# First attention summed by parts over differences of the values; first output projection as one fp32 product

## The chip, the cores and the metric

The kernel runs on the eight cores of one Trainium2 chip, every core on its own 128 tokens. The metric is the device time of one execution in microseconds (us), that of the slowest core. Nothing is exchanged between cores: each core is given the 1024 tokens that end with its own (zeros ahead of the sequence) and computes keys and values for all of them.

## What is computed

One token mixer, then two more layers. The change touches the first mixer only, and there the stick-breaking attention and the output projection:

```python
z = einsum('bqhd,bkhd->bhqk', qb, kb) * scale
log_beta = log_sigmoid(z)
log_1m_beta = where(mask, log_sigmoid(-z), 0.0)          # mask: key before query
cum = cumsum(log_1m_beta, axis=-1)
a = where(mask, exp(log_beta + cum[..., -1:] - cum), 0)  # weight of each key
y_sb = einsum('bhqk,bkhd->bqhd', a, vb) * silu(sb_gate)
mixed = concatenate([y_pool, y_sb, y_mem])
x = x + einsum('bse,ed->bsd', mixed, w_out)
```

So the weight of key s is a_s = beta_s x M_(s+1), where M_s is the product of (1 - beta) over the keys from s up to the query. As beta_s M_(s+1) = M_(s+1) - M_s, the sum over a_s v_s can also be written over M_s (v_(s-1) - v_s), plus one term at the end of the range.

## The kernel before, in words

**Order of the work.** Five engines run lists of instructions written out by hand, tied by semaphores: PE (matmul), ACT, DVE, POOL, and SP, which issues all DMAs from one queue. An instruction that waits holds up everything behind it on its engine. The stages on PE are: values of eight token blocks (L2103), token norms and keys and queries of the first pair of heads, sixteen attention units u = 0 to 15 (the loop `for u in range(UNITS)` of each engine), the output projection `out1`, the convolution layer's 32 blocks, its output, and the last layer.

**Halves.** Most products are made as three matmuls of a shorter float type (fp32r): high half x high, high x low, low x high (`project`, L1786 to L1788). The high half of a 512 KB weight block is an ACT copy (`copy_hi`, L649), the low half a subtraction, on POOL mostly (`weight_lo`, L455) and on DVE for two blocks (L1159). Some products are plain fp32 matmuls, which the trace lists as two PE instructions each: the scores (L1814), the sums (L1798), and the last layer's projections (L2188, L2203).

**One attention unit** handles two heads, 128 queries and 512 keys (384 in the units with `first_col(u)` = 128, one in four). PE writes both heads' scores (`scores`). ACT turns each head's scores into 1 - beta and beta with two sigmoids (`betas`, L661, L662). DVE makes the running product with a scan per head (`products`, L1185), in even units also a small copy of where the next one goes on (L1189), and multiplies product by beta per head (`key_weights`, L1196). PE transposes the result in four pieces (`turn`, L1830); ACT and DVE split it into halves (`weights_hi` L669, `weights_low` L1203); PE multiplies with the values (`attend`, L1843). On DVE the order in unit u is `weights_low(u, 0)`, `products(u + 1)`, `weights_low(u, 1)`, `key_weights(u + 1)`, with the work called `beside(u, ...)` between them: projections, gates, the memory attention, the halo (two tokens ahead, `halo_weights` L1248 and L1249, `halo_values` L1883). PE, ACT and POOL have `beside` lists as well.

**Values.** PE leaves each block of values in a PSUM bank (v0 to v7). ACT scales by the token's norm and writes the high half (L824), DVE the low half (L1390). Then ACT does the token norms and the halves of the weights of the second pair of heads (K1, Q1), whose low halves POOL makes behind two memsets that wait for the first queries' projection (L555 to L562).

**Output projection.** The mixed features lie in `ybuf` (eight chunks). ACT copies each chunk to its high half (`mixed_hi`, L803), POOL subtracts (`mixed_lo`, L507). `out1(c)` runs 24 matmuls of 258 columns for each of eight blocks c; for c = 0 to 3 the first three chunks come early, among the last steps of the memory attention.

```python
def key_weights(u):
    c0 = first_col(u)
    for h in range(2):
        wait(ve, "a_turned", 2 * (u - 1) + h + 1)
        ve.tensor_tensor(at_keys[:, h, c0:], ps[:, Z_BANK + h, c0:], mq[:, u % 2, h, c0 + 1:], ALU.mult)
```

## Time and profile before

| | |
|---|---|
| Time before, median of 3 runs | 518.56 us (517.03 to 518.72) |
| The profiled execution's own time | 523.33 us |
| Its span on the slowest core (core 2), which the page shows | 521.5 us |
| Spans of the eight cores | 509.2 to 521.5 us |
| PE, DVE, ACT, POOL busy share of the span | 91%, 50%, 49%, 42% |

How to read it: an engine's timeline has a row for each instruction, or for several alike (x4): when it began, how long it took, the line of the code, output and input tiles, and in brackets how long the engine had been idle before it and what ended the idle time. Matmuls overlap, so a single row's duration is longer than the distance to the next one. A table by windows has the stretch, its length, the busy time of PE, of its weight loads (PEld), of DVE, ACT and POOL with their counts, the granted clock of PE as a share of full speed, the busy share of the DMA engines, and GB/s. The chain of waits is the work that ended last, followed back from the last instruction; there the durations add up to the span.

### The profile page before, as it was taken

The page shows a single profiled execution, that of the slowest core. Times are in us where ns is not written, and L with a number is a line of the kernel's source. Part 1 is how long each engine was busy: PE and PEld are TensorE (multiplying, and loading weights), DVE is VectorE, ACT ScalarE, POOL GpSimd, SP SyncE. Part 2 cuts the span into 40 slices and gives each one's busy share as a digit, 9 for nine tenths or more (in the row PEclk, how much of TensorE's full clock was granted, in tenths as well). Part 3 has the DMA queues.
Part 4 walks back from the last instruction along what each step waited for, and adds up shares of the span by engine and source line. Part 5 has one row for each costly group of instructions (what it writes and reads, how often), then busy time and mean ns, then how long its engine had stood idle before and what let it go on. Part 6 is the DMA issues. An engine that isn't in the chain of part 4 may idle for free.

```text
span 521.5 us, 7541 instructions; the slowest of 8 cores (509.2 to 521.5 us)
## 1 busy us (share of the span) xinstructions
PE 477.2 (91%) x2938; PEld 417.2 (80%) x2938; DVE 261.9 (50%) x454; ACT 255.9 (49%) x459; POOL 217.1 (42%) x136
## 2 busy tenths in 40 slices
PE   1999979999978978997678999999999999998997
PEld 1888766877867767986567999999999998777776
DVE  2992143675649775868857244334334321334331
ACT  4853303545448775693596485344434642234520
POOL 0030031322227254253949594987888730002200
PEclk9999998999998988978788889899999988889999
DMA  7940310202053032215121264455555599742001
GB/s 194 284 141 0 103 60 0 82 7 75 3 200 127 11 112 82 82 6 198 40 80 43 52 232 162 162 173 192 177 188 181 193 292 342 277 162 80 2 0 41
DMA packets 21891, 63.05 MB, mean 121 GB/s; under 512 B 2912, under 2 KB 7648, under 8 KB 21856
## 3 DMA queue, kind: packets, MB, share of 16 engines
q1 hardware_dynamic: 21856, 62.57, 37.1%
q8 instruction: 24, 0.39, 0.3%
q14 instruction: 11, 0.09, 0.0%
HBM read 62.04 MB, written 0.52 MB: 120 GB/s over the span
## 4 chain that ended last, share of the span: by engine, by line
PE 52%; DVE 4%; ACT 4%; issue 2%; POOL 1%; DVEq 0%; ACTq 0%
PE ps L1786 10%; PE ps L1787 10%; PE ps L1788 10%; PE ps L2203 8%; PE ps L2188 3%; PE ps L2272 1%; PE ps L1843 1%; PE ps L1814 1%; PE ps L1830 1%; PE ps L1883 1%; PE ps L2247 1%; PE ps L1798 1%; DVE weights_a L1159 1%; PE ps L2251 1%; PE ps L2261 1%
## 5 line engine op out<-in xcount | busy, mean ns | idle before, releaser
L455 POOL TENSOR_TENSOR weights_a<-weights_in_a,weights_a 128x1024 fp32r<-128x1024 f32 x52 | 124.9, 2417 | 108.6 <-ACT weights_a L649 108.3
L1787 PE MATMUL ps<-xl,weights_a 128*128 128x258 f32 (+3 forms) x408 | 124.7, 306 | 0.0
L1786 PE MATMUL ps<-xh,weights_a 128*128 128x258 f32 (+3 forms) x280 | 91.8, 328 | 4.9 <-POOL weights_a L455 3.9
L1788 PE MATMUL ps<-xh,weights_a 128*128 128x258 f32 (+3 forms) x280 | 88.2, 315 | 0.0
L1787 PEld LDWEIGHTS ps<-xl,weights_a 128*128 128x128 f32 x408 | 81.9, 201 | 1.5
L649 ACT ACTIVATE weights_a<-weights_in_a 128x1024 fp32r<-128x1024 f32 x54 | 56.7, 1056 | 34.2 <-DMA weights_in_a<-in_w 34.2
L1786 PEld LDWEIGHTS ps<-xh,weights_a 128*128 128x128 f32 x280 | 57.2, 204 | 14.5 <-issue 8.4
L1788 PEld LDWEIGHTS ps<-xh,weights_a 128*128 128x128 f32 x280 | 57.1, 204 | 2.1
L1786 PE MATMUL ps<-xl,weights_a 128*128 128x258 f32 (+1 forms) x176 | 50.5, 287 | 0.0
L1788 PE MATMUL ps<-xl,weights_a 128*128 128x258 f32 (+1 forms) x176 | 50.3, 286 | 0.0
L2103 PE MATMUL ps<-weights_a,xh 128*128 128x512 f32 x128 | 34.8, 403 | 11.0 <-ACT weights_a L809 11.0
L1185 DVE TENSOR_TENSOR_SCAN mq<-mq,ps 128x512 f32<-128x512 f32 (+1 forms) x32 | 37.1, 1199 | 13.7 <-ACT ps L662 13.2
L1203 DVE TENSOR_TENSOR split_a<-ps,split_a 128x512 fp32r<-128x512 f32 (+1 forms) x32 | 20.9, 654 | 44.6 <-ACT split_a L669 44.3
L455 POOL TENSOR_TENSOR weights_b<-weights_in_b,weights_b 128x1024 fp32r<-128x1024 f32 x16 | 39.1, 2461 | 4.6 <-ACT weights_b L649 4.6
L2103 PEld LDWEIGHTS ps<-weights_a,xh 128*128 128x128 f32 x128 | 24.7, 194 | 16.1 <-ACT weights_a L809 10.9
L546 POOL TENSOR_TENSOR st<-st,sm 128x1024 f32<-128x1024 f32 x4 | 7.6, 1893 | 66.9 <-DVE sm L1719 66.9
L1788 PEld LDWEIGHTS ps<-xl,weights_a 128*128 128x128 f32 x176 | 34.6, 197 | 0.0
L1786 PEld LDWEIGHTS ps<-xl,weights_a 128*128 128x128 f32 x176 | 34.3, 195 | 0.0
L669 ACT ACTIVATE split_a<-ps 128x512 fp32r<-128x512 f32 (+1 forms) x32 | 18.1, 566 | 31.0 <-PE ps L1830 30.8
L1787 PE MATMUL ps<-xl,weights_b 128*128 128x256 f32 (+1 forms) x112 | 32.1, 286 | 0.0
L1830 PE MATMUL ps<-cst,at_keys 128*128 128x128 f32 x120 | 21.8, 309 | 9.2 <-DVE split_a L1203 8.8
L1843 PE MATMUL ps<-split_a,vst 128*128 128x256 f32 x120 | 22.8, 312 | 3.0 <-DVE split_a L1203 3.0
(288 smaller groups left out, 1029.2 us busy)
## 6 DMA issues: line engine op xcount, KB each, us to landing
weights_in_a<-in_w SPq DMA_DIRECT2D x70, 512.0 KB, 3.7
weights_in_b<-in_w SPq DMA_DIRECT2D x20, 512.0 KB, 3.7
xin<-in_x SPq DMA_DIRECT2D x8, 512.0 KB, 8.9
weights_in_c<-in_w SPq DMA_DIRECT2D x8, 512.0 KB, 7.5
weights_in_a<-in_w SPq DMA_DIRECT2D x16, 128.0 KB, 7.4
xs<-in_x SPq DMA_DIRECT2D x1, 1032.0 KB, 9.5
weights_in_e<-in_w SPq DMA_DIRECT2D x2, 512.0 KB, 15.1
xw<-in_mem SPq DMA_DIRECT2D x2, 512.0 KB, 7.3
```

Of the source, the lines that this page charges most:

```text
L455: pool.tensor_tensor(wlo[s][:, :, :], wraw[s][:, :, :], whf[s][:, :, :], ALU.subtract).then_inc(sig(f"w_lo{s}"), 1)
L649: weight_hi(sc, lambda o, i: sc.activation(o, i, ACT.Copy), b)
L669: sc.activation(split_a[h][:, c0 // P:, 0, :], ps[:, TURN_BANK, c0:].rearrange("p (b q) -> p b q", q=P), ACT.Copy).then_inc(sig("a_hi"), 1)
L1185: ve.tensor_tensor_scan(m, m, ps[:, Z_BANK + h, c0:][:, ::-1], mq[:, u % 2, h, HALF:], ALU.mult, ALU.bypass).then_inc(sig("product"), 1)
L1203: ve.tensor_tensor(split_a[h][:, c0 // P:, 1, :], ps[:, TURN_BANK, c0:].rearrange("p (b q) -> p b q", q=P), split_a[h].bitcast(F32)[:, c0 ...
L1786: pe.matmul(dst, whi[s][:, k, :], a, start=(n == 0), stop=False)
L1787: pe.matmul(dst, whi[s][:, k, :], z, start=False, stop=False)
L1788: ins = pe.matmul(dst, wlo[s][:, k, :], a, start=False, stop=(n == KC - 1))
L1830: ins = pe.transpose(ps[:, TURN_BANK, c:c + P], at_keys[:, h, c:c + P], ident)
L1843: ins = pe.matmul(ps[:, VALUE_BANK, 2 * P * h:2 * P * h + 2 * P], vst[:, 2 * p + h, j, :], split_a[h][:, c // P, :, :].rearrange("p s q -> ...
L2103: return pe.matmul(bank(use), x[:, k, P * j:P * j + P], values[w][:, :, k, :], start=start, stop=stop)
L2203: ins = pe.matmul(bank(use, slice(0, 2 * P)), tokens[:, k, :], raw[s][:, :, k, :], start=(k == 0 and not adds), stop=(k == KC - 1), skip_g ...
```

## The change

**Attention.** ACT makes one sigmoid per head, 1 - beta. The scan reads it from PSUM and writes the running product M to `mq`; PE transposes M itself. `key_weights`, the second sigmoid and the small copy are gone. The values are replaced by differences, the value one token before minus the token's own. For that ACT writes the scaled values to `vtok` (`values_out`), twelve DMAs on SP's queue (`values_back`, three for two blocks: 112 rows, 15 rows, one row) bring them back one token later into `vback`, DVE subtracts in PSUM (`values_step`), and ACT and DVE split as before. The units with 384 keys get one more matmul per head for the term at the end (`behind`), the halo two more small ones for each of eight. The halo loses its second sigmoid and its multiplication.

**Output projection.** `out1` is one plain fp32 matmul per chunk, from the weights as they were loaded and from `ybuf`. The halves of its eight weight blocks and of the mixed chunks are gone from ACT, POOL and DVE.

**Order.** The first three `values_back` stand ahead of the loads of K1 and Q1 on SP's queue, the fourth between those and the other loads. POOL makes the low halves of K1 and Q1 ahead of its wait for the first queries and its memset.

```diff
@@ -391,6 +399,18 @@
                                  wall[B_V[p]][:, 2 * P * q:2 * P * q + 2 * P]).then_inc(sig(f"v_in{q}"), 16)
+            def values_back(n):
+                j = 2 * n
+                dst = vback[n // 2][:, j % 4:j % 4 + 2, :]
+                sy.wait_ge(sig("v_out"), j + 2)
+                for a, z in ((1, 113), (113, P)):
+                    sy.dma_start(dst[a:z], vtok[a - 1:z - 1, j:j + 2, :]).then_inc(sig(f"v_back{n}"), 16)
+                if n:
+                    sy.dma_start(dst[0:1], vtok[P - 1:P, j - 1:j + 1, :]).then_inc(sig(f"v_back{n}"), 16)
+                else:
+                    sy.dma_start(dst[0:1, 1:2], vtok[P - 1:P, 0:1, :]).then_inc(sig(f"v_back{n}"), 16)
             sy.dma_start(vec[:, :], vecs).then_inc(sig("vec_in"), 16)
...
@@ -408,7 +428,12 @@
             sy.dma_start(pcnt[:, :, :], cnt).then_inc(sig("cnt_in"), 16)
-            for b in STAGE1[0:8]:
+            for n in range(3):
+                values_back(n)
+            for b in STAGE1[0:2]:
+                weights(b)
+            values_back(3)
+            for b in STAGE1[2:8]:
                 weights(b)
...
@@ -549,16 +559,14 @@
                 pool.memset(hq[n][:, :], 0.0).then_inc(sig("hq_zero"), 1)
+            pool.memset(vback[0][0:1, 0, :], 0.0).then_inc(sig("v_first"), 1)
             weight_lo(B_K[0])
             weight_lo(B_Q[0])
-            pool.wait_ge(*marked("acc_done"))
-            pool.memset(mq[:, 0, :, HALF:], 1.0).then_inc(sig("one_ready"), 1)
+            weight_lo(B_K[1])
+            weight_lo(B_Q[1])
             block_used(pool, B_K[0])
             block_used(pool, B_Q[0])
             pool.memset(h_m[:, :], 1.0).then_inc(sig("halo_clear"), 1)
-            pool.memset(h_a[:, :], 0.0).then_inc(sig("halo_clear"), 1)
-            weight_lo(B_K[1])
-            weight_lo(B_Q[1])
             for u in range(UNITS):
...
@@ -658,8 +654,7 @@
                     z = ps[:, Z_BANK + h, c0:]
-                    sc.activation(mq[:, u % 2, h, c0:HALF], z, ACT.Sigmoid, scale=-0.125)
-                    sc.activation(z, z, ACT.Sigmoid, scale=0.125).then_inc(sig("beta_ready"), 1)
+                    sc.activation(z, z, ACT.Sigmoid, scale=-0.125).then_inc(sig("beta_ready"), 1)
             def weights_hi(u, h):
...
@@ -819,10 +793,14 @@
                     .then_inc(sig("sq_ready"), 1)
+            def values_out(j):
+                ready(sc, f"v{j}")
+                sc.activation(vtok[:, j, :], bank(f"v{j}"), ACT.Copy, scale=rtok[:, j, 0:1]).then_inc(sig("v_out"), 1)
             def values_hi(j):
-                ready(sc, f"v{j}")
+                sc.wait_ge(sig("v_step"), j + 1)
                 sc.activation(vst[:, :, j, 0:64], bank(f"v{j}").rearrange("p (n d) -> p n d", d=64),
-                              ACT.Copy, scale=rtok[:, j, 0:1]).then_inc(sig("v_hi"), 1)
+                              ACT.Copy).then_inc(sig("v_hi"), 1)
             def token_norm(a):
...
@@ -848,14 +826,20 @@
             sc.wait_ge(sig("rtok_ready"), 1)
-            for j in range(7):
+            for j in range(6):
+                values_out(j)
+            values_hi(0)
+            values_hi(1)
+            values_out(6)
+            for j in range(2, 6):
                 values_hi(j)
+            values_out(7)
+            values_hi(6)
             token_norm(0)
             token_norm(1)
             values_hi(7)
             copy_hi(B_K[1])
             copy_hi(B_Q[1])
-            sc.wait_ge(sig("one_ready"), 1)
             betas(0)
...
@@ -1180,21 +1148,17 @@
                 for h in range(2):
-                    m = mq[:, u % 2, h, c0:HALF][:, ::-1]
+                    z = ps[:, Z_BANK + h, c0:][:, ::-1]
                     ve.wait_ge(sig("beta_ready"), 2 * u + h + 1)
-                    ve.tensor_tensor_scan(m, m, ps[:, Z_BANK + h, c0:][:, ::-1], mq[:, u % 2, h, HALF:], ALU.mult,
-                                          ALU.bypass).then_inc(sig("product"), 1)
-                ve.wait_ge(sig("product"), 2 * u + 2)
-                if u % 2 == 0:
-                    link(ve.tensor_copy(mq[:, 1, :, HALF:], mq[:, 0, :, c0:c0 + 1]))
-            def key_weights(u):
-                c0 = first_col(u)
-                for h in range(2):
-                    wait(ve, "a_turned", 2 * (u - 1) + h + 1)
-                    ve.tensor_tensor(at_keys[:, h, c0:], ps[:, Z_BANK + h, c0:], mq[:, u % 2, h, c0 + 1:], ALU.mult)\
-                        .then_inc(sig("a_ready"), 1)
+                    wait(ve, "a_turned", 2 * (u - 2) + h + 1)
+                    if u % 2 == 0:
+                        start = ones[:, 0:1]
+                    else:
+                        ve.wait_ge(sig("product"), 2 * (u - 1) + h + 1)
+                        start = mq[:, 0, h, first_col(u - 1):first_col(u - 1) + 1]
+                    ve.tensor_tensor_scan(mq[:, u % 2, h, c0:][:, ::-1], z, cst[:, c0:HALF], start, ALU.mult, ALU.bypass)\
+                        .then_inc(sig("product"), 1)
             def weights_low(u, h):
...
@@ -1385,12 +1348,19 @@
                 ve.tensor_tensor(acc[:, :], acc[:, :], xsq[k % 2][:, :], ALU.add).then_inc(sig("sq_used"), 1)
+            def values_step(j):
+                y = bank(f"v{j}")
+                if j == 0:
+                    ve.wait_ge(sig("v_first"), 1)
+                ve.wait_ge(sig(f"v_back{j // 2}"), 48)
+                ve.wait_ge(sig("v_out"), j + 1)
+                ve.scalar_tensor_tensor(y, y, rtok[:, j, 1:2], vback[j // 4][:, j % 4, :], ALU.mult, ALU.add).then_inc(sig("v_step"), 1)
             def values_lo(j):
                 ve.wait_ge(sig("v_hi"), j + 1)
-                freed(ve.scalar_tensor_tensor(vst[:, :, j, 64:128],
-                                              bank(f"v{j}").rearrange("p (n d) -> p n d", d=64),
-                                              rtok[:, j, 0:1], vst.bitcast(F32)[:, :, j, 0:64],
-                                              ALU.mult, ALU.subtract), f"v{j}")
+                freed(ve.tensor_tensor(vst[:, :, j, 64:128], bank(f"v{j}").rearrange("p (n d) -> p n d", d=64),
+                                       vst.bitcast(F32)[:, :, j, 0:64], ALU.subtract), f"v{j}")
             ve.wait_ge(sig("vec_in"), 16)
...
@@ -1415,8 +1387,17 @@
             ve.wait_ge(sig("hq_zero"), 2)
-            for j in range(7):
-                values_lo(j)
+            ve.wait_ge(sig("rtok_ready"), 1)
+            ve.tensor_scalar(rtok[:, 0:7, 1], rtok[:, 0:7, 0], -1.0, None, ALU.mult)
+            link(ve.scalar_tensor_tensor(rtok[:, 7, 1:2], late[:, P - 1:], rtok[:, 7, 0:1], rtok[:, 7, 0:1], ALU.mult,
+                                         ALU.subtract))
+            values_step(0)
+            for j in range(1, 7):
+                values_step(j)
+                values_lo(j - 1)
+            values_lo(6)
+            values_step(7)
             ve.wait_ge(sig("r_ready"), 1)
...
@@ -1843,6 +1819,12 @@
                                     start=(half + h + n == 0), stop=(half == 1 and c == HALF - P), skip_group_check=True)
+                if c0:
+                    ins = pe.matmul(ps[:, VALUE_BANK, 2 * P * h:2 * P * h + 2 * P], vst[:, 2 * p + h, BLOCKS - 1, :],
+                                    behind[:, :, :].rearrange("p s q -> p (s q)"), start=False, stop=False,
+                                    skip_group_check=True)
                 ins.then_inc(sig("av_done"), 1)
...
@@ -1879,9 +1861,10 @@
                     e = 8 * (p // 2) + 4 * (p % 2) + 2 * h
-                    for j in range(6):
-                        ins = pe.matmul(bank("ha", slice(4 * n, 4 * n + 4)), vst[:, n, j, :], h_split[:, j, :, e:e + 2],
-                                        start=(n + j == 0), stop=(j == 5), skip_group_check=True)
+                    for j in range(BLOCKS):
+                        a = h_split[:, j, :, e:e + 2] if j < 6 else behind[:, :, 0:2]
+                        ins = pe.matmul(bank("ha", slice(4 * n, 4 * n + 4)), vst[:, n, j, :], a,
+                                        start=(n + j == 0), stop=(j == BLOCKS - 1), skip_group_check=True)
                 if last == 8:
...
@@ -1962,8 +1945,24 @@
             def out1(c, first=0, last=KC):
-                project(B_OUT1 + c, f"o{c}", *parts(xh, X_MIX_HI, X_MIX_LO, W), first, last,
-                        chunks=("mix_lo", 0) if c == 0 else None, order=MIX_ORDER)
+                b, use = B_OUT1 + c, f"o{c}"
+                s = SLOT[b]
+                for n in range(first, last):
+                    k = MIX_ORDER[n]
+                    if n == 0:
+                        pe.wait_ge(sig(f"w_in{s}"), 16 * SLOT_TURN[b])
+                        open_bank(use)
+                    if c == 0:
+                        if k < 2:
+                            emptied(pe, f"pm{k}")
+                        elif k < 2 + PAIRS:
+                            pe.wait_ge(sig("y_mixed"), k - 1)
+                        else:
+                            pe.wait_ge(sig("m_mixed"), k - 5)
+                    ins = pe.matmul(bank(use, slice(0, W)), wraw[s][:, k, :], ybuf[:, k, :], start=(n == 0),
+                                    stop=(n == KC - 1))
+                if last == KC:
+                    filled(ins, use)
             def beside(u, at):
...
@@ -612,31 +618,21 @@
                     pooling(0)
-                    mixed_lo(2)
-                    halo_lo()
                     pooling(1)
...
-            weight_lo(B_OUT1 + 3)
-            mixed_lo(3)
-            mixed_lo(4)
             memory_gate(0)
-            mixed_lo(5)
             attention_gate(3)
-            mixed_lo(6)
             memory_gate(1)
-            mixed_lo(7)
-            for b in range(B_OUT1 + 5, SPLIT):
+            for b in range(B_CONV, SPLIT):
                 weight_lo(b)
...
```

## Rows read from the trace of the kernel before

**Rows 1.** PE's timeline, stalls of 70 to 290: start, us, engine, line, tiles, [idle before <-releaser]

```profile
77.88 0.80 PE L1786 MATMUL ps<-xh,weights_a 128*128 128x512 f32 x1 [3.90 <-POOL weights_a L455]
...
168.71 1.08 PE L1830 MATMUL ps<-cst,at_keys 128*128 128x128 f32 x4 [2.14 <-DVE split_a L1203]
...
194.17 1.09 PE L1830 MATMUL ps<-cst,at_keys 128*128 128x128 f32 x4 [3.76 <-DVE split_a L1203]
...
239.50 0.36 PE L1919 MATMUL ps<-mkh,xl 128*128 128x256 f32 x1 [3.52 <-issue]
...
253.17 0.39 PE L1919 MATMUL ps<-mkh,xl 128*128 128x256 f32 x1 [2.09 <-DVE xw L1242]
...
269.96 0.62 PE L1843 MATMUL ps<-split_a,vst 128*128 128x256 f32 x3 [2.97 <-DVE split_a L1203]
...
287.25 0.30 PE L1940 MATMUL ps<-xl,mvs 128*128 128x128 f32 x1 [2.05 <-DVE xl L1353]
```

**Rows 2.** DVE's timeline: one row of each kind of work that goes

```profile
185.60 1.28 DVE L1196 TENSOR_TENSOR at_keys<-ps,mq 128x512 f32<-128x512 f32 x2
...
189.94 2.93 DVE L1249 TENSOR_TENSOR h_a<-h_a,h_m 128x768 f32<-128x768 f32 x1
...
247.28 2.27 DVE L1189 COPY mq<-mq 128x2 f32<-128x2 f32 x1
...
283.45 3.05 DVE L1159 TENSOR_TENSOR weights_a<-weights_in_a,weights_a 128x1024 fp32r<-128x1024 f32 x1
```

**Rows 3.** groups of ACT by line and form, second sigmoid: busy us, mean ns

```profile
L662 ACT ACTIVATE ps<-ps 128x512 f32<-128x512 f32 x24 | 14.4, 601 | 0.0
```

**Rows 4.** windows of core 2: busy per engine, granted clock of PE, DMA share, GB/s

```profile
75.00:84.00 9.00, 6.12 (x16) 3.47 (x17) 2.84 (x2) 0.52 (x1) 5.15 (x3) 0.62 0.00 0
...
155.00:168.00 13.00, 11.55 (x73) 10.03 (x73) 12.88 (x17) 11.33 (x26) 9.95 (x9) 0.87 0.29 92
...
192.00:201.00 9.00, 6.83 (x39) 6.86 (x40) 7.42 (x13) 2.89 (x5) 5.81 (x6) 0.62 0.15 39
...
306.00:342.00 36.00, 36.00 (x280) 35.94 (x279) 15.18 (x36) 19.85 (x33) 28.25 (x13) 0.87 0.50 168
```

**Rows 5.** timelines of SP, ACT, DVE, POOL, 48 to 80: values and first weight halves

```profile
48.01 3.58 ACT L824 ACTIVATE vst<-ps,rtok 128x512 fp32r<-128x512 f32 x6
...
64.06 1.06 ACT L649 ACTIVATE weights_a<-weights_in_a 128x1024 fp32r<-128x1024 f32 x1 [1.53 <-DMA weights_in_a<-in_w]
...
48.80 4.04 DVE L1390 SCALAR_TENSOR_TENSOR vst<-ps,rtok,vst 128x512 fp32r<-128x512 f32 x6 [9.96 <-ACT vst L824]
...
58.50 2.79 SPq L369 DMA_DIRECT2D weights_in_a<-in_w  x4
...
75.49 4.66 POOL L455 TENSOR_TENSOR weights_a<-weights_in_a,weights_a 128x1024 fp32r<-128x1024 f32 x2
```

**Rows 6.** DMA issues by line: KB each, median us from issue to landing

```profile
weights_in_a<-in_w SPq DMA_DIRECT2D x70, 512.0 KB, 3.7
...
xin<-in_x SPq DMA_DIRECT2D x8, 512.0 KB, 8.9
```

**Rows 7.** the chain that ended last: start, us, engine, tile, line, instructions

```profile
218.68 2.58 PE ps L1883 x24
...
221.25 0.58 PE ps L1843 x4
...
446.23 4.20 PE ps L2203 x16
...
511.94 6.92 PE ps L2203 x32
```

**Rows 8.** PE's timeline: 48 half-word matmuls lie between these two starts

```profile
306.95 0.30 PE L1786 MATMUL ps<-xh,weights_a 128*128 128x258 f32 x1
...
313.36 0.30 PE L1786 MATMUL ps<-xl,weights_a 128*128 128x258 f32 x1
```

**Rows 9.** windows of core 0, the same die: columns as in rows 4

```profile
306.00:342.00 36.00, 36.00 (x301) 35.94 (x300) 16.02 (x39) 22.58 (x37) 29.50 (x14) 1.00 0.56 185
```

102 lines of the change are left out of this document (26 added, 76 removed).

## The prediction, made before the change was run

> **What bounds the kernel now.** I read the page first: PE is busy 91% of the span and every other engine half of it or less, so a saved microsecond of ACT or DVE counts only where PE stands still for it. So the second view is PE's timeline, for the gaps. The reader should see that between 70 and 290 us PE stops again and again for 2 to 4 us, and that the releaser is mostly DVE [rows 1]. The third view is DVE's: in the 13 us ahead of the gap at 168.71 DVE is busy 12.88 us [rows 4], and ahead of the gap at 194.17 it runs a pair of key weights, the halo and the halo's multiplication almost without a pause [rows 2]. There the attention is bound by DVE, elsewhere by PE. The fourth view is the granted clock. After the gaps it falls to the lower of its two levels, 1.2 in place of 2.4 GHz, for a part of the stretch: the mean over 75 to 84 is 0.62, over 192 to 201 again 0.62 [rows 4]. So a gap costs about twice what the timeline says. From 306 us on PE has no gap; there only PE's own work counts, at a clock of 0.87 on core 2 [rows 4].
>
> **A: values and the first weight halves.** Before, PE stops 3.90 us at 77.88 for POOL's low half of K1 [rows 1], which POOL began at 75.49 only [rows 5] because two memsets and the wait for the first queries stood ahead of it. Now it waits for ACT's high half alone, but ACT gets there later, through the shift. That chain from 48.0, when ACT starts on the values: two outputs 1.2 (3.58 / 6 each); three DMA issues, so two more at 0.70 (2.79 / 4), 1.4 [rows 5]; landing 3.7, the median of a 512 KB load [rows 6]; six DVE steps and five low halves at 0.67 (4.04 / 6), 7.4; output 7, 0.6; issues and landing of the fourth pair 5.1; a step and a high half 1.3; four norm instructions 2.4 and a high half 0.6; the copy of K1 1.06; its low half 2.33 (4.66 / 2) [rows 5]. Sum 27.1: ready at 75.1 instead of 77.88. PE is there at 73.98, so a wait of 1.1 is left and 2.8 are gained. PE was busy 6.12 us of 75 to 84 at 0.62 [rows 4]; at full clock that is up to 6.12 x 0.38 = 2.3 less, and I take half. Together -4.0. The trace has no DMA from SBUF to SBUF. Its bounds: nothing waits any more, -3.9 - 2.3 = -6.2; or both landings take 8.9, as the token loads in a full queue did [rows 6], 10.4 later, +7.6. The 3.7 is nearer: the size is the same and the queue is empty then. Behind SP's new waits stand the loads of K1 and Q1, which wait for the last block of values anyway, and of K2 and Q2, which are pushed back some 4 us and are first used in attention unit 0, long after. Behind ACT's new waits stand the norms, counted above, and `betas(0)`, which waits for PE's scores. On DVE `key_read(0, 0)` stands behind the last step, and still precedes the queries.
>
> **B: the gaps in the attention.** Removed on DVE: 32 key weights at 0.64 (1.28 a pair), the copies, of which one takes 2.27, the halo's 2.93, two low halves, one of 3.05 [rows 2]. Removed on ACT: 32 sigmoids at 0.60 [rows 3], so 1.2 in a unit. Gap by gap [rows 1]: 168.71, DVE full, one pair less, -1.3 of 2.14; 194.17, a pair and the halo's 2.93 are 4.2, all of 3.76; 239.50, where the memory keys come late on DVE behind a loaded ACT, -1.2 of 3.52; 253.17, behind the copy and two pairs, all of 2.09; 269.96, where ACT is late with exponentials, -1.2 of 2.97; 287.25, the low half of 3.05 stood right ahead of what PE waits for, all of 2.05. Sum -11.6. What is late next is ACT: at 239.50 and 269.96 table loads, copies and exponentials stay, so more than half of both gaps stays. Where PE has no gap, the shorter chain is worth nothing. Bounds: only the gaps whose immediate cause is deleted (253.17 and 287.25), -4.1; all six, -16.5.
>
> **C: the clock after these gaps.** The stretch 192 to 201 had 6.83 us of PE work at 0.62 [rows 4], so a gap that closes gives back up to 2.6. Three close (194.17, 253.17, 287.25): 0 to -7.8. I take half, -4.0, since small gaps stay near all three.
>
> **D: added matmuls.** The end term is 8 matmuls like those of `attend` at 0.145 (0.58 / 4), 1.2; the halo gets 16 at 0.108 (2.58 / 24), 1.7 [rows 7]. Together +2.9, all on PE.
>
> **E: the output projection.** Before, 192 matmuls of 258 columns. At full clock one takes 36 / 301 = 0.120 [rows 9], at the throttled one (313.36 - 306.95) / 48 = 0.1335 [rows 8]. The plain fp32 matmul of 256 columns takes 4.20 / 8 = 0.525 where the clock was throttled and 6.92 / 16 = 0.4325 at full speed [rows 7]; for 258 columns 0.529 and 0.436. So 64 x (0.436 - 0.359) = +4.9 at full clock, 64 x (0.529 - 0.4005) = +8.2 throttled. One fp32 matmul replaces three and is still dearer. The work saved on ACT, POOL and DVE is hidden after 290 us, where PE has no gap; ahead of that it is in B. I take +6.5, since core 2 was throttled for part of that stretch only: 0.87 over 306 to 342 [rows 4], while core 0 of the same die ran those 36 us at 1.00 [rows 9]. The Trainium skill speaks against the change here: "TensorE: Matmul & The Clock Gate", Part 1, says that once three cores of a die run dense matmuls a current limiter takes the whole die to 13/16 of the clock and holds it while the load lasts, so all-core matmuls are to be budgeted at that rate. By the page E would be +8.2 and the time 1.7 later; core 0 does not bear it out.
>
> **Sum.** -4.0 - 11.6 - 4.0 + 2.9 + 6.5 = -10.2. The profiled execution took 523.33, so 513.1 in it. It was 4.77 slower than the median, 518.56, so 508.4 there.
>
> **Rivals.** *PE stays the bound (slower).* The freed time on DVE and ACT only uncovers the next late thing, while D and E are paid in full. Place: `out1`, where PE has no gap to pay from. A -2.8, B -4.1, C 0, D +2.9, E +8.2: +4.2, 522.8. It decides once A, B and C together bring less than the 9.4 to 11.1 of D and E. For it: at 239.50 and 269.96 ACT is next in line. Against it: DVE is saturated ahead of two of the largest gaps, and the work that goes is exactly there.
>
> *The clock comes back too.* With the gaps gone PE stays at its upper level: A -6.2, B -11.6, C -7.8, D +2.9, E +4.9: -17.8, 500.8. For it: both stretches of 0.62 follow a gap of almost 4 us. Against it: gaps of 2 us and more stay.
>
> *The shift is slow.* Both landings at 8.9: A +7.6 in place of -4.0, the rest as forecast: +1.4, 520.0. The wait for POOL gives way to one for `vback`. For it: nothing in the trace shows such a transfer, and twelve DMAs queue with four weight loads. Against it: the DMA engines are idle at 48 us.
>
> **How the numbers follow.** The forecast's case has 0.46, the clock's 0.24, PE as the bound 0.17, the slow shift 0.08; 0.05 is for what I don't see. About 0.3% (1.6 us) is what a measurement of this kernel can tell from no change. Faster holds nearly all of the first two and a part of the rest, 0.74; the same 0.08; slower 0.18. The range runs from below the clock's case, 494, past the slow shift to the slower case, 522.5; the forecast's own range is 503 to 514.
>
> **What would show it.** After: in A the wait at `project` for POOL shrinks from 3.9 to about 1; if the first values step waits over 5 us for `vback` after the first output, A is wrong. In B the gaps at 194, 253 and 287 vanish and those at 239 and 270 stay with ACT ahead of them; if the total of PE's idle time between 84 and 290 falls by less than 5 us, B is wrong. C: clock near 1.00 after where those gaps were. E: the projection shows 128 plain fp32 instructions and takes 28 to 34 us; if a matmul there takes less than 0.36, it gains instead of losing. The prediction as a whole is wrong if the stretch up to the projection's start does not shrink by at least 10 us.

## The result, and the profile after

| | before | after |
|---|---|---|
| Time, median | 518.2 us (517.03 to 518.72, 4 runs) | 497.51 us (495.99 to 500.42, 4 runs) |
| Ratio, 95% interval | | 0.961, 0.9555 to 0.9666 |
| The profiled execution, span of its slowest core | 523.33 us, 521.5 | 500.42 us, 498.6 |

The change takes off 20.7 us. The forecast was 10.2: the direction was right, the size half of what came. In some executions the cores of one die ran at a lower granted clock throughout; the comparisons leave them out, and where few others were left the experiments below are compared by the **middle span**, the median span over all cores at the usual clock. It is 512.5 us for the kernel before (272 cores) and 492.2 for the change (148 cores), 20.3 apart; in four sets of runs the change had 492.9, 492.2, 492.4 and 491.6.

The page of the changed kernel, engines and the clock of the 40 slices (12.5 us each):

```profile
PE 467.3 (94%) x2898; PEld 409.0 (82%) x2898; DVE 242.2 (49%) x423; ACT 233.3 (47%) x414; POOL 196.5 (39%) x120
PE   1999998999999998996979999999999999998997
PEclk9999997999999998858889999999999999999999
```

PE has a larger share of a shorter span, and from the 22nd slice on the clock shows no digit below 9. The waits of PE on core 2, "line <- releaser: us in total, times, longest":

```profile
PE ps L1902 <- issue: 3.8, 1, 3.8
PE ps L1761 <- POOL weights_a L480: 3.2, 1, 3.2
PE ps L1913 <- POOL xw L551: 2.7, 1, 2.7
PE ps L1805 <- DVE split_a L1167: 2.1, 3, 1.4
...
PE ps L1882 <- DVE h_split L1220: 1.9, 1, 1.9
PE ps L1761 <- DVE xw L1206: 0.7, 1, 0.7
```

Against [rows 1]: the wait for POOL ahead of K1 is still there (3.90, now 3.2). The gap for `issue` is there (3.52, now 3.8). Of gaps ahead of a turn the kernel before had three, 8.8 us in all; [rows 1] shows two of them, the third (2.87) is this one:

```profile
154.90 0.87 PE L1830 MATMUL ps<-cst,at_keys 128*128 128x128 f32 x3 [2.87 <-DVE split_a L1203]
```

They have become three of at most 1.4. Those of 253, 270 and 287 are gone; new is one of 2.7 for POOL, ahead of the turn of the memory's weights, where there was one of 0.28. The windows of core 2, with PE's busy time and the granted clock, against [rows 4]:

```profile
74.00:84.00 10.00, 7.17 (x19) 4.36 (x20) 6.72 (x6) 3.66 (x5) 5.34 (x3) 0.66 0.00 0
...
268.00:299.00 31.00, 31.00 (x158) 27.30 (x157) 12.82 (x34) 14.60 (x32) 11.49 (x7) 1.00 0.44 136
299.00:414.00 115.00, 114.89 (x964) 114.64 (x963) 42.74 (x98) 55.73 (x81) 85.92 (x36) 1.00 0.61 195
203.00:224.00 21.00, 21.00 (x115) 18.45 (x114) 5.78 (x9) 12.61 (x20) 3.64 (x3) 0.67 0.12 38
```

The projection (268 to 299) and the convolution behind it run at 1.00 on the core that was at 0.87 in [rows 4]. Inside 74 to 84 the lower level is still there, as before, and inside 203 to 224, where PE was busy for all 21 us. Three shorter stretches at the lower level are left besides, behind the gaps of 1.9 (for `h_split`), 3.8 and 2.7 us:

```profile
196.00:198.00 2.00, 2.00 (x11) 2.00 (x10) 2.00 (x4) 1.11 (x2) 0.00 (x0) 0.50 0.00 0
233.00:239.00 6.00, 5.20 (x20) 3.89 (x20) 4.13 (x7) 0.60 (x1) 0.00 (x0) 0.50 0.48 192
257.00:260.00 3.00, 3.00 (x16) 3.00 (x15) 1.57 (x7) 1.87 (x4) 1.98 (x3) 0.50 0.00 0
```

**By stage.** I cut every core's PE records at the first `turn` and the end of the last `attend`. Idle is the stretch less the union of the records; clock is the sum over the records of their time x (1 - granted clock). Medians of the eight cores of one profile, in us (the change has two profiles on two chips; the second is that of c0 below):

| stretch | before: length, idle, clock | after | after, second profile |
|---|---|---|---|
| to the first turn | 78.6, 4.3, 2.8 | 74.4, 1.7, 0.9 | 73.7, 1.6, 0.0 |
| attention | 191.5, 22.7, 17.5 | 175.5, 11.8, 8.5 | 177.7, 12.1, 10.8 |
| projection to the end | 235.5, 4.2, 12.2 | 228.7, 2.5, 0.0 | 228.4, 2.5, 0.0 |

The third row of before needs care. Its 12.2 us are mostly the stretches at 0.81 of that one execution: three other kernels that keep the halves or the attention of before (e1, e2, e5 below) took 228.4 to 229.2 us there, with a clock cost of 0 to 2.5. So this part did not become faster; that one execution stood 4.77 us above the median. With e5's idle time (4.7) and clock (1.7) in the third row, idle time falls from 31.7 to 16.0 and 16.2 us and the clock cost from 22.0 to 9.4 and 10.8. **So closed gaps gave some 15.6 us and the clock 11.2 to 12.6**; matmul work added some 5.5 (D and E below). By these medians that makes 21 to 23 us for the 20.3 measured. The mean granted clock of whole executions, 0.953 before and 0.979 after (medians over the cores counted above), gives more, 24.1 and 10.3 us, but it counts idle time inside the low stretches too.

### The profile page after: what moved, and what is told of

The parts are those of the page before. It is cut to its first block, busy times and chain, and to the rows that moved or that the text cites. A ratio compares the mean times of both kernels' runs of the same rounds, so it can differ in the third digit from the quotient of the medians.

```text
span 498.6 us, 7403 instructions; the slowest of 8 cores (485.4 to 498.6 us)
## 1 busy us (share of the span) xinstructions
PE 467.3 (94%) x2898; PEld 409.0 (82%) x2898; DVE 242.2 (49%) x423; ACT 233.3 (47%) x414; POOL 196.5 (39%) x120
## 4 chain that ended last, share of the span: by engine, by line
PE 71%; DVE 7%; ACT 6%; issue 5%; DMA 4%; POOL 4%; SPq 2%; DVEq 0%; POOLq 0%; ACTq 0%
PE ps L1761 11%; PE ps L1762 11%; PE ps L1763 11%; PE ps L2201 8%; PE ps L2102 7%; PE ps L1962 6%; DMA weights_in_a<-in_w 3%; PE ps L1866 2%; PE ps L1819 2%; PE ps L1789 2%; DMA vback<-vtok 2%; POOL weights_a L480 2%; PE ps L1805 2%; PE ps L2186 1%; PE ps L2270 1%
## 5 line engine op out<-in xcount | busy, mean ns | idle before, releaser
L480 POOL TENSOR_TENSOR weights_a<-weights_in_a,weights_a 128x1024 fp32r<-128x1024 f32 x48 | 115.8, 2424 | 141.4 <-ACT weights_a L645 140.9
L1762 PE MATMUL ps<-xl,weights_a 128*128 128x258 f32 (+3 forms) x408 | 121.7, 298 | 0.0
L1762 PEld LDWEIGHTS ps<-xl,weights_a 128*128 128x128 f32 x408 | 78.5, 192 | 1.5
L1761 PE MATMUL ps<-xh,weights_a 128*128 128x258 f32 (+3 forms) x232 | 74.9, 323 | 4.6 <-POOL weights_a L480 3.2
L1763 PE MATMUL ps<-xh,weights_a 128*128 128x258 f32 (+3 forms) x232 | 71.9, 310 | 0.0
L645 ACT ACTIVATE weights_a<-weights_in_a 128x1024 fp32r<-128x1024 f32 x48 | 50.3, 1055 | 32.4 <-DMA weights_in_a<-in_w 32.2
L1761 PEld LDWEIGHTS ps<-xh,weights_a 128*128 128x128 f32 x232 | 45.0, 194 | 13.3 <-issue 8.3
L1761 PE MATMUL ps<-xl,weights_a 128*128 128x258 f32 (+1 forms) x176 | 50.0, 284 | 0.0
L1763 PE MATMUL ps<-xl,weights_a 128*128 128x258 f32 (+1 forms) x176 | 49.5, 281 | 0.0
L1167 DVE TENSOR_TENSOR split_a<-ps,split_a 128x512 fp32r<-128x512 f32 (+1 forms) x32 | 20.9, 655 | 55.2 <-ACT split_a L664 55.1
L1763 PEld LDWEIGHTS ps<-xh,weights_a 128*128 128x128 f32 x232 | 44.7, 193 | 2.2
L480 POOL TENSOR_TENSOR weights_b<-weights_in_b,weights_b 128x1024 fp32r<-128x1024 f32 x14 | 33.4, 2393 | 6.0 <-ACT weights_b L645 5.9
L1763 PEld LDWEIGHTS ps<-xl,weights_a 128*128 128x128 f32 x176 | 33.6, 191 | 0.0
L1761 PEld LDWEIGHTS ps<-xl,weights_a 128*128 128x128 f32 x176 | 33.2, 189 | 0.0
L1762 PE MATMUL ps<-xl,weights_b 128*128 128x256 f32 (+1 forms) x112 | 31.5, 281 | 0.0
L1761 PE MATMUL ps<-xl,weights_b 128*128 128x256 f32 (+1 forms) x80 | 22.8, 285 | 0.0
L1763 PE MATMUL ps<-xl,weights_b 128*128 128x256 f32 (+1 forms) x80 | 22.5, 281 | 0.0
## 6 DMA issues: line engine op xcount, KB each, us to landing
weights_in_a<-in_w SPq DMA_DIRECT2D x70, 512.0 KB, 4.3
weights_in_b<-in_w SPq DMA_DIRECT2D x20, 512.0 KB, 4.4
xin<-in_x SPq DMA_DIRECT2D x8, 512.0 KB, 9.8
weights_in_c<-in_w SPq DMA_DIRECT2D x8, 512.0 KB, 9.0
weights_in_e<-in_w SPq DMA_DIRECT2D x2, 512.0 KB, 13.8
```

What stands on the lines that cost most here:

```text
L480: pool.tensor_tensor(wlo[s][:, :, :], wraw[s][:, :, :], whf[s][:, :, :], ALU.subtract).then_inc(sig(f"w_lo{s}"), 1)
L645: weight_hi(sc, lambda o, i: sc.activation(o, i, ACT.Copy), b)
L1167: ve.tensor_tensor(split_a[h][:, c0 // P:, 1, :], ps[:, TURN_BANK, c0:].rearrange("p (b q) -> p b q", q=P), split_a[h].bitcast(F32)[:, c0 ...
L1761: pe.matmul(dst, whi[s][:, k, :], a, start=(n == 0), stop=False)
L1762: pe.matmul(dst, whi[s][:, k, :], z, start=False, stop=False)
L1763: ins = pe.matmul(dst, wlo[s][:, k, :], a, start=False, stop=(n == KC - 1))
```

## The experiments

Each kernel is the change, or the kernel before, with one thing altered. Gains and losses are by middle span; with the few executions of each kernel, 1 to 2 us of such a difference are open (the four sets of the change lie 1.3 apart).

**Projection alone (e1), all but the projection (e2).** e1 is the kernel before with `out1` in plain fp32; e2 is the change with the halves.

```diff
-                project(B_OUT1 + c, f"o{c}", *parts(xh, X_MIX_HI, X_MIX_LO, W), first, last, ...)
+                    ins = pe.matmul(bank(use, slice(0, W)), wraw[s][:, k, :], ybuf[:, k, :], ...)
```

> The kernel before with the new output projection alone (plain fp32, no halves of its weights and of the mixed chunks); attention and values as before. Theory (the gain is the attention's, through gaps that close and the clock that comes back after them): PE pays 4.9 to 8.2 us for dearer matmuls and saves the gap of 2.05 at 287, its half clock (up to 2.6) and a part of the 2.97 at 270, as ACT, POOL and DVE lose the halves there: between -1 and +4 us against before. Rival (the gain is the projection's: the halves on ACT, POOL and DVE held the end of the attention, and fp32 matmuls leave PE unthrottled): 6 us or more faster.

> The change without its projection: attention by parts, the shift, POOL's new order, but the projection in halves as before. Theory: nearly all of the gain, 15 to 20 us faster than before, with the gap near 287 still there. Rival (the gain is the projection's): at most 8 us faster. If the two parts add up, this gain and that of the projection alone give the whole 20.7.

Measured: e1 518.73 us, ratio 1.0005 (0.9976 to 1.0035), middle span 512.0 against 512.5. e2 503.03 us, ratio 0.9673 (0.9573 to 0.9774), middle span 496.6. Both theories held. The projection is worth 4.4 inside the change and nothing alone, and the two parts give 0.5 + 15.9 of the 20.3. Where the 4.4 lie is open: e2's profile, of an execution with a middle span of 493.6, took 229.2 us from the projection on, 0.5 to 0.8 more than the change. Why it costs nothing alone is seen with e5, which has the halves. The first and last matmuls of the projection and the one that follows, core 2, the change first, then e5:

```profile
267.43 0.38 PE L1962 MATMUL ps<-ybuf,weights_in_a 128*128 128x258 f32 x1
...
298.23 0.81 PE L1962 MATMUL ps<-ybuf,weights_in_a 128*128 128x258 f32 x3
298.69 0.47 PE L1761 MATMUL ps<-xl,weights_a 128*128 128x258 f32 x1
```

```profile
272.15 0.28 PE L1786 MATMUL ps<-xh,weights_a 128*128 128x258 f32 x1
...
278.56 0.30 PE L1940 MATMUL ps<-xl,mvs 128*128 128x128 f32 x1 [2.05 <-DVE xl L1353]
...
303.58 0.28 PE L1786 MATMUL ps<-xl,weights_a 128*128 128x258 f32 x1
```

Both stretches last 31.3 to 31.4 us. The 128 plain records have 28.0 us of it to themselves, the 192 of the halves 24.5: 3.5 more work. The gap of 2.05 us, and the clock of 0.74 over the 6.6 us from there (278.4 to 285 in e5's windows), come back.

**POOL's order alone (e5).** The kernel before, with POOL making the low halves of K1 and Q1 ahead of its memsets and waits.

```diff
+            weight_lo(B_K[1])
+            weight_lo(B_Q[1])
             block_used(pool, B_K[0])
...
-            weight_lo(B_K[1])
-            weight_lo(B_Q[1])
```

> The kernel before with one thing changed: POOL makes the low halves of K1 and Q1 ahead of its wait for the first queries and its memsets. No shift. Theory: the low half of K1 is ready near 68, so the gap of 3.90 at 77.88 goes and with it the half clock over 76 to 83 (up to 2.3): 4 to 6 us faster than before. Rival (the next late thing is the first scores' sigmoids, so PE only waits later): at most 2 us faster.

Measured: 511.89 us, ratio 0.9854 (0.9778 to 0.9929), middle span 505.6. The stretch to the first turn is 72.0 us on a middle core in place of 78.6: idle 4.3 to 0.4, clock 2.8 to 0. A gap of 3.9 us cost 6.6 there, 6.9 in the whole span, more than the theory gave it. Two calls that only move are worth a third of the change's gain, without any shift. The change has the same order and the shift ahead of it, and wins 4.2 to 4.9 there.

**Parts of the attention's work put back (e3, e4, e6, e12, e13, e9).** In all of them the results of what is put back are used by nobody.

```diff
# e3: key weights on VectorE, TensorE waits for them
+                    ve.tensor_tensor(at_keys[:, h, c0:], ps[:, Z_BANK + h, c0:], mq[:, u % 2, h, c0:], ALU.mult)
# e4: second sigmoid on ScalarE
+                    sc.activation(at_keys[:, h, c0:], z, ACT.Sigmoid, scale=0.125)
# e6: halo's multiplication on VectorE
+                ve.tensor_tensor(h_a[:, :], h_m[:, 0:3 * 256], h_m[:, 1:], ALU.mult).then_inc(sig("halo_a"), 1)
# e12: small copy on VectorE
+                    link(ve.tensor_copy(kept[:, :, :], mq[:, 0, :, c0:c0 + 1]))
# e13: e3 and e4; e9: all four
```

In e13 and e9 the second sigmoid goes into the product's buffer, and so it waits for the key weights and the turn of two units before; ScalarE's idle time ahead of it is 4.9 us in e4 and e13 and 5.5 in e9, so these waits add little.

> The changed kernel with the 32 multiplications of product by weight put back on DVE in their old place, with PE waiting for them as before; their results are not used. Theory (DVE was the bound at the gaps): DVE gets back 20 us of work in the attention, gaps of 1 to 4 us with DVE as the releaser come back near 168 and 194, and half clock after them: 6 to 14 us slower than the changed kernel. Rival (ACT's second sigmoid, or the shorter chain at units where nothing is saturated, made the gain): less than 3 us slower.

> The changed kernel with ScalarE making the second sigmoid of each head again (32 of 0.6 us, results unused), in front of the one that is used. Theory (a part alone is mostly hidden, as VectorE's key weights were): 1 to 3 us slower than the change, the gaps at the memory scores and at unit 13 each 0.5 to 1.2 longer, no new one over 2 us. Rival (the sigmoid stands in the chain from the scores to the scan, 16 times, and so is the larger part of B): idle time in the attention from 12 to 17 or more, 5 to 10 us slower than the change.

> The changed kernel with the 2.9 us multiplication of the halo back on VectorE behind the scan (its result is used by nobody; the high half of the halo waits for it as before). Theory (each gap of TensorE costs its idle time and about as much again in clock): the gap that went at unit 9's turn comes back with 2 to 3 us, and behind it 3.4 to 6.8 us at the lower clock, 1.7 to 3.4 lost: 3 to 6 us slower than the change, 501 to 505. Rival (VectorE is so free now that the 2.9 us are hidden, and the gain came from the shorter chain of the key weights alone): 0 to 1 us, no new gap.

> The changed kernel with only the small copy in every second unit back on VectorE (two elements in each row, behind both scans, with the wait for it; eight of them, one read 2.27 us beside GpSimd). Theory (the slack is used up jointly): hidden alone, 0 to 2 us slower than the change, no gap over 2 us that the change does not have. Rival (the copy is what made VectorE late, since it waits for the scans and blocks the queue): the gaps of 3.8 at unit 9's turn or of 2.1 at the memory scores come back, 6 to 10 us slower.

> The changed kernel with key weights on VectorE and the second sigmoid on ScalarE both back, without the copy and the halo's product. Theory (the two lie in one chain from scores over sigmoid, scan and key weights to the turn, so their delays add up in each unit and pass the slack): idle time in the attention 17 to 21, attention 186 to 191, 9 to 13 us slower than the change. Rival (the copy carries the rest): the sum of the two alone, attention 181 to 184, 4 to 6 us slower.

> The changed kernel with all the attention work that the change took from VectorE and ScalarE put back beside it, results unused: 32 key weights (TensorE waits for them), the small copy in every second unit, the halo's multiplication, and the second sigmoid in front of the first. The values by parts, the order of GpSimd and the plain projection stay. Theory (B as it was priced: the sum of this work set the gaps, each part alone is hidden by the slack that the others left): the gaps of 3.8 at unit 9's turn, 1.2 and 2.1 at the memory scores and 3 to 4 at unit 13 come back; idle time in the attention from 12 to 19 to 22 us, time lost to the clock from 9 to 10 to 14 to 17; 10 to 15 us slower than the change, 507 to 512. Rival (the gaps went because of the projection's halves, which were also split among ScalarE, GpSimd and VectorE in units 10 to 15): idle below 15, 2 to 5 us slower than the change.

| put back | middle span (cores) | against 492.2 |
|---|---|---|
| e6 halo's multiplication | 492.6 (30) | +0.4 |
| e12 small copy | 495.2 (18) | +3.0 |
| e4 second sigmoid | 496.2 (26) | +4.0 |
| e3 key weights | 497.2 (34) | +5.0 |
| e13 key weights and sigmoid | 501.1 (22) | +8.9 |
| e9 all four | 509.6 (24) | +17.4 |

e9 took 517.12 and 518.23 us, about what the kernel before takes. Its PE waits on core 4:

```profile
PE ps L1829 <- DVE split_a L1186: 6.5, 3, 3.8
PE ps L1843 <- DVE split_a L1186: 4.7, 2, 4.1
PE ps L1926 <- DVE xw L1225: 3.3, 2, 2.1
PE ps L1926 <- issue: 3.3, 1, 3.3
```

The gaps of 3.76, 2.09 and 2.97 of [rows 1] are back (3.8 at unit 9's turn, 2.1, 4.1). The attention of a middle core of e5 (work of before), the change (its second profile), e13 and e9, one window each, columns as above:

```profile
81.30:272.30 191.00, 168.92 (x1040) 143.12 (x1041) 135.75 (x211) 116.22 (x220) 86.65 (x67) 0.90 0.23 75
```

```profile
82.50:260.00 177.50, 166.01 (x1064) 141.74 (x1063) 109.46 (x170) 96.39 (x178) 78.73 (x61) 0.93 0.25 81
```

```profile
81.70:267.10 185.40, 170.21 (x1064) 144.62 (x1063) 127.12 (x201) 110.29 (x208) 79.08 (x61) 0.92 0.24 78
```

```profile
81.90:274.60 192.70, 171.83 (x1064) 145.58 (x1063) 131.93 (x209) 110.55 (x208) 79.55 (x61) 0.90 0.23 75
```

The change and e9 issue the same 1064 matmuls, yet PE is busy 5.8 us longer in e9: the same work at a lower clock. Stretch less busy is 11.5 us in the change and 20.9 in e9. So 9.4 us of gaps came with 5.8 us of clock. That the work put back sets the gaps holds; at 17.4 us it cost more than the 10 to 15 expected. What fell are the claims on single parts. e3 (5.0), e4 (4.0) and e12 (3.0) came out between theory and rival: 6 to 14 or under 3, 1 to 3 or 5 to 10, 0 to 2 or 6 to 10. e6's theory said 3 to 6 us; the multiplication is hidden, and only a gap of 0.9 us shows. e13's theory said that key weights and sigmoid use up a slack together; they cost the sum of the two (9.0), just under its 9 to 13. The four alone make 12.4, together 17.4; with the 1 to 2 us that each difference leaves open, the 5.0 between them are certain in sign more than in size. A part of them can be seen: the gap of 3.8 at unit 9's turn is in none of e3, e4, e6 and e12 and only 0.8 in e13, and in e9 VectorE makes the multiplication of 2.93 us just ahead of it. 0.84 + 2.93 is e9's 3.75: what is nearly hidden alone is paid in full once key weights and sigmoid have used the slack.

**The halo's narrow matmuls (e11, e8).** e11 leaves the end term of the halo out of the computation, 16 matmuls of four columns; e8 keeps them all and puts steps of a projection between the heads.

```diff
# e11
-                    for j in range(BLOCKS):
+                    for j in range(6):
# e8
-                    halo_values(1, 5)
+                    for n in range(1, 5):
+                        halo_values(n, n + 1)
+                        own(B_PV[1], "pv1", n - 1, n, U0)
```

> The changed kernel without the end term of the halo: the 16 four-column matmuls of the two last blocks of values are left out. It prices the larger part of D, and the clock there. Theory (the stretch at half clock from 203 to 217 us is tied to the run of 64 such matmuls): 16 fewer take 1.7 us at the full clock and 3.4 at half, and the stretch shrinks from 10 to 14 us to 7 to 10; 2.5 to 5 us faster than the change. Rival (the stretch is tied to the gap of 1.9 us ahead of it): its start and length stay, 1.7 to 3.4 us faster by the matmuls alone.

> The changed kernel with the 56 four-column matmuls of units 11's second and third place no longer in two runs of 32 and 24, but eight at a time with a step of the second pooled projection (three matmuls of 272 columns) between them; the same instructions in all. Theory (the clock falls to the lower level in that stretch because of the run of narrow matmuls, where TensorE has no gap): the 10 to 14 us at 0.5 seen at 203 to 217 us shrink, 3 to 6 us faster than the change. Rival (the clock there follows the gap of 1.9 us ahead of the memory keys' sum, 13 us earlier): the stretch stays, and since unit 12 has less to do beside its chain, 0 to 2 us slower.

The groups of these matmuls, core 2, "xcount | busy, mean ns", for the change and for e11:

```profile
L1866 PE MATMUL ps<-h_split,vst 128*128 128x4 f32 x48 | 9.5, 313 | 0.0
L1866 PE MATMUL ps<-behind,vst 128*128 128x4 f32 x16 | 4.1, 328 | 0.0
```

```profile
L1866 PE MATMUL ps<-h_split,vst 128*128 128x4 f32 x48 | 6.4, 264 | 0.0
```

Two such groups overlap, so their times don't add up. The distances do, core 2 of the change:

```profile
206.37 0.73 PE L1866 MATMUL ps<-h_split,vst 128*128 128x4 f32 x6
206.96 0.36 PE L1866 MATMUL ps<-behind,vst 128*128 128x4 f32 x2
...
209.74 1.42 PE L1866 MATMUL ps<-h_split,vst 128*128 128x4 f32 x6
211.02 0.57 PE L1866 MATMUL ps<-behind,vst 128*128 128x4 f32 x2
211.44 1.42 PE L1866 MATMUL ps<-h_split,vst 128*128 128x4 f32 x6
```

The first eight take 0.81 us, 0.10 each ([rows 7] had 0.108). From 209.74 eight take 1.70, 0.21 each, at the lower level. That is the window of 203 to 224 with clock 0.67 and no idle time. The kernel before has the stretch too, behind its 48 such matmuls and again without a gap: 224 to 230, shown below under C. By the profile's clock it lasts 6.8 to 10.2 us on the eight cores before, 10.2 to 13.7 with the change's 64, and 6.8 to 10.2 again in e11, which has 48; the gap of 1.9 us ahead stays in all three. e11 has a middle span of 489.4, 2.8 below the change; in its attention PE's records less their clock cost fall from 154.5 to 152.8 us, 1.7 as priced, and the clock cost from 8.5 to 10.8 to 6.8. e11's theory holds. e8's theory fell: with the heads spread the middle span is 496.5, 4.3 longer (its rival said 0 to 2), the clock cost of the attention 12.9 and its idle time 13.9. The low stretch covered the spread matmuls too and lasted 13.7 to 20.5 us, and unit 12 had less to hide its chain. So the stretch goes with these matmuls, but the cure isn't to spread them.

**A better version (e7, e14, e15), and one that was not (e10).** ScalarE makes the high halves of K1 and Q1 while it waits for the shifted values:

```diff
             values_out(7)
+            copy_hi(B_K[1])
+            copy_hi(B_Q[1])
             values_hi(6)
...
             values_hi(7)
-            copy_hi(B_K[1])
-            copy_hi(B_Q[1])
             betas(0)
# e10 besides:
                 if here == (13, 1):
+                    memory_scores(0)
+                    memory_scores(1)
                     memory_scores(2)
```

> The changed kernel with ScalarE making the high halves of K1 and Q1 right behind the last values output, while it waits for the shifted values, and no longer behind the norms. Theory (the shift's landing sets K1's low half, and the gap there costs idle time and clock): the wait for GpSimd of 0.5 to 3.2 us ahead of K1 vanishes on all cores, the 0.5 clock at 76 us too, the first turn comes at 81 to 83 us on every core in place of 81 to 88; 2 to 5 us faster than the change, 493 to 497. Rival (the next late thing is right behind: the small copies on VectorE and the norms that wait for the same landing): the first turn stays where it was, 0 to 1 us.

> The kernel with the high halves of K1 and Q1 ahead of the norms once more. From its two undisturbed runs (494.9 and 495.2) and the change's 496 to 499: 1.5 to 4 us faster than the change on this chip, stretch up to the first turn 71 to 72 us on every core. Rival (the microseconds won there are lost again in the attention, whose waits do not depend on when it starts): attention 2 to 3 us longer, no difference within 1 us.

> The high halves of K1 and Q1 ahead of the norms, for a firm time. Theory (idle time and clock ahead of K1 are worth what they cost): 2 to 4 us faster than the change beside it, 493 to 496. Rival (the attention gives it back): within 1 us of it.

> The kernel with the high halves of K1 and Q1 ahead of the norms, and the first two memory scores moved from unit 12's last place to unit 13's first, ahead of the third and fourth. Theory (that gap of 3 us is a wait for the stacked memory keys, and TensorE has the last matmuls of unit 12 and the turn and scores of unit 13 to do meanwhile; its idle time and the 3.4 to 6.8 us at half clock behind it both go): the gap shrinks below 1, 3 to 5 us faster than with the high halves alone (495), so 490 to 492. Rival (VectorE's first maximum then waits for the scores and holds back unit 13's low half): the gap moves to unit 13 with 2 to 3 us, 495 within 1.5.

The reason stands in the timeline of the change, core 2:

```profile
61.28 1.83 SPq L408 DMA_DIRECT2D vback<-vtok  x2
...
69.06 0.76 DVE L1358 SCALAR_TENSOR_TENSOR ps<-ps,rtok,vback 128x512 f32<-128x512 f32 x1 [8.43 <-DMA vback<-vtok]
...
73.31 1.99 ACT L645 ACTIVATE weights_a<-weights_in_a 128x1024 fp32r<-128x1024 f32 x2
...
74.44 4.66 POOL L480 TENSOR_TENSOR weights_a<-weights_in_a,weights_a 128x1024 fp32r<-128x1024 f32 x2 [34.94 <-ACT weights_a L645]
...
76.83 0.80 PE L1761 MATMUL ps<-xh,weights_a 128*128 128x512 f32 x1 [3.24 <-POOL weights_a L480]
```

ScalarE made the high halves (73.31) only behind the step that waits for the last shifted pair (69.06), so POOL began at 74.44 and PE at 76.83. In e7, core 2, POOL starts 10 us earlier:

```profile
64.24 4.76 POOL L480 TENSOR_TENSOR weights_a<-weights_in_a,weights_a 128x1024 fp32r<-128x1024 f32 x2 [27.93 <-ACT weights_a L645]
...
67.22 0.76 DVE L1358 SCALAR_TENSOR_TENSOR ps<-ps,rtok,vback 128x512 f32<-128x512 f32 x1 [7.13 <-DMA vback<-vtok]
```

e7 ran at 494.85 and 495.16 us with no idle time ahead of K1 on any core; the stretch to the first turn is 70.7 to 72.2 us. Its middle spans in three sets (e7, e14, e15) are 490.6, 489.9 and 490.6, all below the four of the change: 1.9 us faster than 492.2 (490.3 over all). Against the set of the change beside each it is 1.5, 2.5 and 1.0, so e15's 2 to 4 were not reached. Ahead of the first turn 2.2 to 2.9 us are won (74.4 and 73.7 to 71.5); whether the attention gives the rest back can't be told (177.1 us against 175.5 and 177.7). e10 has 493.9, 3.6 longer than e7. Its rival was right about the place, core 2:

```profile
229.07 0.58 PE L1819 MATMUL ps<-split_a,vst 128*128 128x256 f32 x1 [4.16 <-DVE split_a L1167]
```

The gap moved to an `attend` that waits for VectorE, and grew: 4.16 us where the rival said 2 to 3.

**The change again (c0, c1, c2).** Three further sets, for comparison on the same chip: 498.72; 495.62 to 500.2; 495.31 and 495.57 us. They back the table by stage: their profiles have no stretch at 0.81 behind the attention.

> The changed kernel itself, so that the kernels beside it can be compared with it on one chip. From the first comparison (ratio 0.961) 496 to 501 us. Theory (what was mis-sized is the clock): in the attention the time at the lower clock costs about 8 us on a middle core where the kernel before lost 17, and the part behind the attention takes about 228.5 us on every core, with no stretch at 0.81. Rival (the stretches at 0.81 seen in the profile of before belong to the kernel and the projection took them away): then they are missing here, but present in every profile that keeps the halves, which the two earlier profiles with halves already speak against.

> The changed kernel once more, beside the three others on one chip: 495 to 500 us, attention 175 to 178 us on a middle core, idle 12, lost to the clock 8 to 11.

> The changed kernel beside the next one: 495 to 500 us, the stretch up to the first turn 72 to 77 us.

## Why the prediction was half right

The runs let each step be sized, with the stretches of the table by stage and e5 for the projection.

| step | forecast | measured | from |
|---|---|---|---|
| A first turn | -4.0 | -4.2 to -4.9 | 78.6 to 74.4 and 73.7 |
| B gaps | -11.6 | -13.1 | attention idle 22.7 to 11.8; behind it 4.7 (e5) to 2.5 |
| C clock after gaps | -4.0 | -8.4 to -10.7 | attention 17.5 to 8.5 and 10.8; behind it 1.7 (e5) to 0 |
| D added matmuls | +2.9 | +2.0 | attention, records less clock, 152.5 to 154.5 |
| E projection | +6.5 | +3.5 | 24.5 to 28.0 |
| sum | -10.2 | -20.2 to -23.2 | measured end to end -20.7, by middle span -20.3 |

**A was right**, with its chain: low half of K1 forecast ready at 75.1; POOL's first of two ended at 74.44 + 4.66 / 2 = 76.8 on core 2 and at 72.6 on core 5. The landing of the shift holds the chain, as said. The sign that the prediction named spoke against A all the same: the first values step waited over 5 us for `vback`, 5.25 to 5.56 on the eight cores.

```profile
53.28 1.42 DVE L1358 SCALAR_TENSOR_TENSOR ps<-ps,rtok,vback 128x512 f32<-128x512 f32 x2 [5.29 <-DMA vback<-vtok]
```

The sign was set tighter than the chain, which itself puts this step at 48.0 + 1.2 + 1.4 + 3.7 = 54.3.

**B was right in size**, in part by luck. On core 2 the six places priced gave 8.6 us and not 11.6: 0.7, 3.8, -0.3, 2.1, 0.3 and 2.1 in the order of [rows 1]. The other 2.9 of the 11.5 us that core 2 gained came from gaps that the prediction leaves out, above all that of 2.87 at 154.90, of which 0.4 is left, and one of 1.17 at 250.33. The gap at 239.50, which [rows 1] puts down to `issue` and the text to VectorE and ScalarE, stayed (3.81). At 269.96 the gap for VectorE went, but POOL, until then busy with the pooled windows, now holds up PE for 2.71 close by: 2.97 + 0.66 + 0.28 became 2.71, the 1.2 less that were forecast, though not ScalarE but POOL is what is late. With the copy alone put back (e12) the gap ahead of the `attend` returns with 2.2 to 2.9 us. The gap at 194.17 was priced as one pair of key weights and the halo's multiplication; either alone is hidden or nearly so (e3, e6).

**C is the step that failed**: "I take half, since small gaps stay near all three", with a bound from three gaps. It came to 8.4 to 10.7 us in place of 4.0. The lower level stood behind each of the seven gaps of 2 us and more in the attention and ahead of the projection on core 2, not behind three, and mostly went with them. Behind two of the gaps that C leaves out, behind that of 269.96, and behind the halo's matmuls, core 2 of before:

```profile
155.00:158.00 3.00, 3.00 (x15) 3.00 (x16) 2.92 (x5) 3.00 (x7) 0.97 (x2) 0.50 0.02 5
169.00:172.00 3.00, 3.00 (x7) 1.60 (x6) 2.93 (x5) 0.60 (x1) 2.02 (x1) 0.50 0.06 23
271.00:277.00 6.00, 5.06 (x24) 4.53 (x22) 3.85 (x13) 3.95 (x8) 6.00 (x5) 0.50 0.01 3
...
224.00:230.00 6.00, 6.00 (x22) 4.17 (x23) 2.54 (x4) 5.92 (x12) 4.10 (x3) 0.50 0.01 1
```

e5 shows it without any other change: 3.9 us of gap went with 2.8 of clock. e1 shows it for one gap: 2.05 us went, and behind the attention 1.7 of clock (e5) became 0. e9 shows it backward: 9.4 and 5.8. In these three a gap costs 1.6 to 1.8 times what the timeline says; the text ahead said "about twice", and the sum then credited C for three gaps and halved that. In A too half was taken, 1.15, and 1.9 to 2.8 came.

**E was mis-sized.** The plain matmul cost what was forecast (28.0 / 64 = 0.4375 against 0.436 a matmul). But the term took the mean of the full and the throttled clock, and 0.81 was of that execution: the change runs the stretch at 1.00. And the halves had taken 24.5 us, not 64 x 0.359 = 23.0; a part of them ran behind the gap of 2.05, at the lower level. Together the two make the 3.0 us by which E was too dear. The rule of the Trainium skill weighed there ("TensorE: Matmul & The Clock Gate", Part 1), that dense matmuls on three cores of a die bring 13/16 of the clock as long as the load lasts, is not borne out by the profile of the change: all eight cores ran from the end of the attention to the last matmul in 228.4 to 229.0 us without it. The sentence that PE has no gap from 306 us on overlooks one of 1.76 us at 478.36, which has no part in E.

**D** was priced at the full clock; leaving out e11's 16 matmuls gave 2.8 us, not 1.7.

Of the rivals, *The clock comes back too* (500.8, chance 0.24) comes nearest: its C -7.8 and E +4.9 are nearer than the forecast's, its B is the same, and its A of -6.2 is too large. But PE did not stay at its upper level, as this rival has it: 8.5 to 10.8 us of clock are left in the attention. *PE stays the bound* and *The shift is slow* did not come.

## What to carry to other kernels

Where the granted clock falls behind a gap, price a gap with its clock from the start: sum time x (1 - clock) over all stretches at the lower level, and ask of each whether its gap goes, rather than crediting the few gaps whose cause is deleted. Before a throttled level goes into a term, look whether every core and a second execution show it. And look for work that only stands in the wrong order: two calls moved on POOL alone gave 6.9 us, two on ScalarE took another 1.9 off the change.

## What was not expected of the hardware

The lower level also came where PE had no gap at all: over 203 to 224 us of the change it was busy all 21 us, at a granted clock of 0.67, in a run of 64 matmuls of four columns each, which took 0.21 us each there in place of 0.108. The kernel before had it already behind its 48, over 224 to 230 at 0.50, and the prediction did not look there. Leaving 16 out gave back 2.8 us where their work was 1.7, and with steps of a projection between the heads the low stretch grew (clock cost of the attention 12.9 us). And the level of 0.81, which core 2 showed five times behind its attention in the profile of before and all eight cores at least once, is in none of the profiles of e1, e2, e5, e7, e8, e9, e11 and the change's first two, whose eight cores all took that part in 228 to 231 us.
